# Issuing the expert down matrices from a second DMA queue

### What is the reference?

```python
def _expert_choice_ffn(h, w_router, w_gate, w_up, w_down):
    b, t, _ = h.shape
    cap = EC_CAPACITY * t // N_EXPERTS                  # 2 * t / 16: 16 context and 32 latent tokens
    aff = jax.nn.softmax((h @ w_router).astype(jnp.float32), axis=-1)
    gates, idx = lax.top_k(aff.transpose(0, 2, 1), cap)
    bidx = jnp.arange(b)[:, None, None]
    xs = h[bidx, idx]
    hid = (jax.nn.silu(jnp.einsum("becd,edf->becf", xs, w_gate))
           * jnp.einsum("becd,edf->becf", xs, w_up))
    ye = jnp.einsum("becf,efd->becd", hid, w_down) * gates[..., None].astype(h.dtype)
    return jnp.zeros_like(h).at[bidx, idx].add(ye)
```

### What was edited?

ACT issues the down matrices of experts 2 to 15 on its own DMA queue. Its issue stands after its wait for the down product of expert u, which frees the slot for expert u + 2, and ahead of its two copies of that product. SP issues the gate and up matrices, and the down matrices of experts 0 and 1.

```diff
                 with sp.Fori(0, 3 * NE // SLOTS - 1) as turn:
-                    for n in range(SLOTS):
+                    for n in (0, 1, 3, 4):
                         sp.wait_ge(T["ring_used"].sem, l * LAYER_BLOCKS + RING_BASE + 1 + PLAIN_BLOCKS + n + turn * SLOTS)
                         load_expert(n, (w_gate, w_up, w_down)[n % 3], turn * (SLOTS // 3) + SLOTS // 3 + n // 3)
...
                     act.wait_ge(done["ring_used"], at_block(l, gu + 2))
                     o = SLOT_E * (u % PACK)
+                    if u + 2 < NE:
+                        slot = (3 * u + 2) % SLOTS
+                        act.dma_start(slot_of(slot).rearrange("p (k n) -> p k n", k=4),
+                                      w_down[ds(l, 1), ds(u + 2, 1)].rearrange("a e (k p) n -> p (a e k) n", p=128)).then_inc(slot_in[slot], 16)
                     copy(ye_s[o:o + CAP_S, u // PACK % 2, 0:512], PS[0:CAP_S, 4 + u % 2, :])
                     copy(ye_p[o:o + CAP_P, u // PACK % 2, 0:512], PS[CAP_S:ROWS, 4 + u % 2, :])\
                         .then_inc(T["ex_act"].mark((u, "d")), 1)
```

### What does the profiler show before the change?

One profiled execution on the slowest core, in us unless ns is written; L12 is line 12 of the kernel. 1 busy time (PEld: TensorE's weight loads), 2 busy tenths in 40 slices (PEclk: granted clock), 3 DMA queues, 4 the chain that ended last, 5 costly groups with the idle time before them and its releaser, 6 DMA issues.

```text
span 1961.7 us, 30102 instructions
## 1 busy us (share of the span) xinstructions
PE 1702.7 (87%) x11971; PEld 970.4 (49%) x11971; DVE 642.7 (33%) x1309; ACT 462.5 (24%) x1096; POOL 133.3 (7%) x152
## 2 busy tenths in 40 slices
PE   4898999999899779888579799999999995898884
PEld 3448865555555443323245597556555554332322
DVE  2475434322421232222326743524033114122224
ACT  2442441022500211111144324212142003111111
POOL 2004110100000000000200311110000000000000
PEclk8999999999999889999889999999999997999997
DMA  9424412323213439999842523231432043799980
GB/s 328 148 86 175 174 60 86 50 90 114 81 43 129 171 119 394 394 394 394 295 172 86 210 85 107 92 78 14 153 89 75 12 171 129 293 394 394 394 324 33
DMA packets 165644, 344.85 MB, mean 176 GB/s; under 512 B 21131, under 2 KB 23267, under 8 KB 165377
## 3 DMA queue, kind: packets, MB, share of 16 engines
q1 hardware_dynamic: 162560, 338.52, 48.1%
q0 software_dynamic: 2944, 4.39, 1.1%
HBM read 339.47 MB, written 3.41 MB: 175 GB/s over the span
## 4 chain that ended last, share of the span: by engine, by line
PE 71%; DMA 12%; DVE 6%; issue 4%; ACT 4%; DVEq 1%; PEld 1%; ACTq 0%; SPq 0%; PEldq 0%; POOL 0%; POOLq 0%
PE PS L737 22%; DMA arena<-in_w_expert_up_dram 11%; PE PS L1477 8%; PE PS L744 4%; PE PS L1377 4%; PE PS L1336 4%; PE PS L709 3%; PE PS L1265 3%; PE PS L1500 2%; PE PS L1202 2%; PE PS L919 2%; PE PS L927 1%; ACT hT L1561 1%; PE PS L931 1%; PE PS L785 1%
## 5 line engine op out<-in xcount | busy, mean ns | idle before, releaser
L737 PE MATMUL PS<-hT,ring 128*128 128x384 f32 x1344 | 449.8, 489 | 4.4 <-issue 2.3
L737 PEld LDWEIGHTS PS<-hT,ring 128*128 128x128 f32 x1344 | 251.9, 190 | 190.4 <-issue 18.9
L1477 PE MATMUL PS<-ring,arena 128*48 128x512 f32 x768 | 236.1, 613 | 37.5 <-DMA arena<-in_w_expert_up_dram 20.6
L1525 ACT ACTIVATE arena<-PS 128x512 f32<-128x512 f32 (+5 forms) x252 | 116.5, 497 | 519.8 <-PE PS L1500 147.1
L1477 PEld LDWEIGHTS PS<-ring,arena 128*48 128x48 f32 x768 | 68.7, 126 | 200.4 <-issue 167.3
L1477 PE MATMUL PS<-arena 128*48 128x512 f32 x256 | 119.6, 623 | 0.0
L2373 DVE TENSOR_TENSOR hT<-arena,PS 48x512 f32<-48x512 f32 x32 | 22.1, 690 | 248.9 <-ACT arena L1815 248.9
L1377 PE MATMUL PS<-arena,ring 128*128 128x384 f32 x256 | 85.0, 487 | 2.7 <-DVE arena L2278 2.7
L1336 PE MATMUL PS<-arena,ring 128*128 128x384 f32 x256 | 85.7, 487 | 1.5 <-ACT arena L1525 1.5
L744 PE MATMUL PS<-ring,hT 128*128 128x512 f32 x192 | 85.1, 597 | 0.7 <-issue 0.5
L1265 PE MATMUL PS<-hT,ring 128*128 128x384 f32 x256 | 85.5, 488 | 0.0
(11 more groups left out here) (332 smaller groups left out, 2113.2 us busy)
## 6 DMA issues: line engine op xcount, KB each, us to landing
ring<-in_w_expert_gate_dram SPq DMA_DIRECT2D x32, 2048.0 KB, 17.4
ring<-in_w_in_dram SPq DMA_DIRECT2D x26, 2048.0 KB, 9.5
ring<-in_ada_w_dram SPq DMA_DIRECT2D x24, 2048.0 KB, 16.6
ring<-in_w_expert_up_dram SPq DMA_DIRECT2D x16, 2048.0 KB, 22.0
ring<-in_w_expert_down_dram SPq DMA_DIRECT2D x16, 2048.0 KB, 19.2
arena<-in_w_expert_up_dram SPq DMA_DIRECT2D x16, 2048.0 KB, 21.9
arena<-in_w_expert_down_dram SPq DMA_DIRECT2D x16, 2048.0 KB, 19.0
ring<-in_w_out_dram SPq DMA_DIRECT2D x4, 2048.0 KB, 8.3
```

The source lines that it names most:

```text
L737: ins = mm(out, w[:, k, 128 * c:128 * c + 128], hT[:, k, :], start=k == 0, stop=k == KT - 1)
L1477: ins = mm(PS[64 * n:64 * n + ROWS, u % 2, :], xsT[:, k, u, :], expert_view(3 * u + n)[:, k, :], start=k == 0, stop=k == KT - 1)
L1525: return f(out, in_, ACT.Copy)
```

### How fast was the old version?

| | |
|---|---|
| median of three runs | 1965.46 us (1964.28 to 1965.94) |
| the profiled execution: time, span | 1963.25 us, 1961.7 us |
| PE busy | 1702.7 us, 87% of the span |
| ACT busy | 462.5 us, 24% |
| DVE busy | 642.7 us, 33% |
| DMA queue of SP | 338.52 MB, 48.1% of 16 engines' span |
| chain that ended last, by engine | PE 71%, DMA 12%, DVE 6%, issue 4%, ACT 4% |
| landing of a down matrix after its issue, median | 19.2 us in ring, 19.0 us in arena |
| landing of an up matrix after its issue, median | 22.0 us in ring, 21.9 us in arena |

### What did the forecast say?

The prediction took the kernel to be bound by its transfers where the change acts; a last up landing 5.3 us late in each of two layers adds 10.6 us, giving 1976.0 us, range 1967.5 to 1982.0 us.

### Did it help?

Run time stayed within half a per cent, up by 0.29%.

The changed kernel takes 1970.26 us (median of 8 runs; 1963.37 to 1971.86), against 1964.34 us for the kernel before. The ratio is 1.0029, 95% interval 1.0016 to 1.0042: 5.7 us slower (3.1 to 8.2). The forecast was 1976 us; the way was right and the size about twice too large.

What follows compares the result with a forecast made beforehand.

Steps and rivals of the forecast that it cites:

- No gain in the rate or by earlier issue: Expert stage, layer 0: DMA engines busy throughout at 391 to 396 GB/s, so earlier issue buys nothing.
- The way to the other side: Two queues move more: 1% more rate over two 220 us stages gives back 4.4 us; chance of faster 0.07.
- ACT's issue is free: ACT's issue should take 0.4 us, in an idle of 5.7 us before its next activation, and cost nothing.
- 2 x 5.3 us by the last landing: Each layer's last up matrix lands late by expert 15's down matrix, 2.10 MB at 394 GB/s: 5.3 us, twice.
- 941.3 us, then 8.8 us of product: End of layer 0's expert stage: the last up landing, then its product, on the path that sets the end.

Runs made afterwards that it cites:

- ACT from expert 10 on: Against the changed kernel, ACT issues only the down matrices of experts 10 to 15 and SP all matrices of the experts before 10; 1973.0 us, ratio 1.0045.

### Why was the prediction right in its way and too large in its size?

**The main cause.** The loss comes from the order in which two transfers at the end of each layer's expert stage are served. With ACT's own queue, the down matrix of expert 15 no longer stands behind all that SP has issued, and is served while SP's queue still holds expert 15's up matrix, for which PE is waiting. The last up matrix landed 5.0 us later in layer 0 and 4.5 us later in layer 1. With only this one down matrix issued by ACT, the kernel took 10.8 us more (ratio 1.0055, 1.0042 to 1.0068); with no second queue at all, and SP exchanging the issues of these two matrices, ratio 1.0062 (1.0042 to 1.0082); and with this one matrix given back to SP and all the others left to ACT, 1.0009 (0.9999 to 1.002). The change itself made 5.7 us (ratio 1.0029), where some 10.6 us were forecast.

**No gain in the rate or by earlier issue: right.** The prediction held that full DMA engines leave nothing to win. Before and after they moved 391 to 397 GB/s in this stretch at a share of 1.04 to 1.05. The way to the other side (two queues move more) didn't occur.

**ACT's issue is free: right.** It took 0.38 to 0.42 us, in a time when ACT had been idle (4.65 us before expert 13's copies).

**2 x 5.3 us by the last landing: nearly right.** The prediction put the last up matrix of each layer behind all the bytes of the down matrix. Measured were 5.0 + 4.5 = 9.5 us, and 5.2 + 4.6 us in a second profile of the change. ACT's issue came at 929.9 us and not near 923 us, as had been said, but its 2.10 MB still landed 3.1 us ahead of the up matrix.

**The step that failed** is the one behind it: "941.3 us, then 8.8 us of product", that is, the gate and up product of expert 15 behind that landing, taken as of fixed length. After the change this product took 7.12 us in both layers. That is 1.7 us back in each, 3.4 us in all; 9.5 less 3.4 is the 6.1 us by which the two stages are longer. The product's 8.82 us before were not its own length, but that of a product which began at a granted clock of 0.69 in the window; 26 of the 32 gate and up products in either trace take 6.9 to 7.1 us. The prediction priced only the delay, and not that other products of PE may then fall into the stretches of lower clock.

The 6.1 us of the two stages (6.4 us in the second profile) are near the 5.7 us measured over eight executions. Outside the stages the two profiled executions gave back another 6.1 and 5.0 us. In the first, the part between the stages took 713.4 us instead of 717.0 us, and two PE pieces of the closing section (L1509, L709) 11.52 us instead of 13.84 us. But these two were the fastest and the second fastest of their eight executions, and none near the median was profiled, so how much of this lies in the 5.7 us is not known.

**Where the low clock falls is part of the size, in both directions.** With only the last down matrix on ACT, all the delay sits in one wait of 7.6 us before the last product; the clock fell to 0.50 (1.2 GHz) in it, and the product took 9.70 us. In the full change each expert's up matrix is overtaken by its own down matrix, those of experts 12 to 15 in layer 0 are all late by 4.9 to 5.0 us, and the wait before the last product stays at 2.5 us. That is 2.6 us in layer 0 (9.70 against 7.12 us) and 2.7 us in layer 1 between two kernels whose last landings are about equally late (5.6 and 5.1 us against 5.0 and 4.5 us). That the clock falls to its lower level when PE stands idle is also in the Trainium skill ("TensorE: Matmul & The Clock Gate", section "What's actually happening"), and the 0.50 in that wait agrees.

**What stays open.** The last wait is 2.4 us before and 2.5 us after, and yet one product starts at a lowered clock and the other does not. Each trace has as many slow products (8.5 to 8.8 us), 6 of 32, but at other experts: 9, 12 and 15 of both layers before, 7, 10 and 13 of both layers after. In the other profiles too they mostly come back at every third expert, sometimes at the second or fourth; where they fall changes with the kernel, and in one variant (ACT from expert 10 on) with the layer: 8.82 us at the last expert of layer 0, 7.12 us at that of layer 1. What sets this was not found. So the 3.4 us of the change are measured, in both its profiles, but no run shows that they are a gain which the second queue brings.

### What carries over to other kernels?

Here the DMA engines were full, and a second queue added no rate; it only let its transfers overtake those waiting in the first. Before moving a load, ask what it will be served ahead of, and whether that one is awaited sooner. While all loads shift alike, such a change is hidden; the bill comes at the first load that is overtaken (10.5 us late where two went ahead of it) and at the last. And take a product's length from many of its kind, not from the one at the end: a duration of 8.8 us where others take 7.1 is a clock, and may be gone after the change.

### What was not expected of the hardware?

The two queues shared the DMA engines evenly by packets, and so not by bytes: from 934 to 940 us of the kernel after, ACT's queue had 390 packets with 1.60 MB and SP's 393 with 0.78 MB. Nearly every packet is a row, 4 KB of a down matrix or 2 KB of a gate or up matrix, so the queue with the longer rows got the larger part of the rate. Still a down matrix landed only 12.3 to 12.8 us after its issue in the median, though two thirds of the rate move it in some 8 us: of the one issued at 929.90 us, no packet was moved before 932 us, and 23 of its 528 before 934 us. An issue by SP in the full queue took 7.3 to 7.4 us in the median for an up matrix before, and 3.3 to 3.5 us after, when SP's queue held less.
